# Key decay of the context tokens in a chunked recurrence, done by GpSimd

## The reference, cut to the part that the change touches

The first of two transformer blocks mixes tokens by attention and by a gated linear recurrence (4 heads of 128 features, two directions). The recurrence runs over 256 context tokens first, whose outputs aren't needed, and goes on over the 512 main tokens.

## Time and profile before

| | before |
|---|---|
| time, median of 3 runs | 1806.61 us (1806.41 to 1806.83) |
| profiled execution: its own time, and its span | 1809.84 us, 1808.1 us |
| TensorE matmul busy | 1666.6 us (92%) |
| VectorE busy | 734.8 us (41%) |
| ScalarE busy | 526.0 us (29%) |
| GpSimd busy | 131.9 us (7%) |
| 401.5 to 418 us of the span, inside the levels | TensorE 14.90, VectorE 16.50, GpSimd 0.00 of 16.5 us |

### The profile page before, as it was taken

One profiled execution on the slowest core, in us unless ns is written; L12 is line 12 of the kernel. 1 busy time (PEld: TensorE's weight loads), 2 busy tenths in 40 slices (PEclk: granted clock), 3 DMA queues, 4 the chain that ended last, 5 costly groups with the idle time before them and its releaser, 6 DMA issues. The chain is left out here.

```text
span 1808.1 us, 24864 instructions
## 1 busy us (share of the span) xinstructions
PE 1666.6 (92%) x10686; PEld 1167.7 (65%) x10686; DVE 734.8 (41%) x1091; ACT 526.0 (29%) x951; POOL 131.9 (7%) x112
## 2 busy tenths in 40 slices
PE   3989998988984999999999989998889999999997
PEld 1768887766543443444434378887776588888885
DVE  3333224889434122122221467745546333333333
ACT  3311213832231111111111343225455241423231
POOL 0011000000000000000000012214420020101010
PEclk9999999999996999999999989999999999999998
DMA  9211112036435999999999922210004142232101
GB/s 361 82 52 65 71 47 93 1 147 229 176 135 225 417 431 429 429 430 431 430 429 431 408 97 94 94 47 1 4 3 152 36 163 97 98 104 103 65 1 47
DMA packets 61718, 323.31 MB, mean 179 GB/s; under 512 B 6348, under 2 KB 6684, under 8 KB 46888
## 3 DMA queue, kind: packets, MB, share of 16 engines
q1 hardware_dynamic: 61608, 321.71, 44.5%
HBM read 315.41 MB, written 6.29 MB: 178 GB/s over the span
## 5 line engine op out<-in xcount | busy, mean ns | idle before, releaser
L1737 PE MATMUL bank<-ring,xinT 128*64 128x512 f32 x544 | 120.0, 594 | 1.7 <-ACT slot_affinity L1815 1.7
L616 DVE TENSOR_TENSOR in_w_lo<-ring,in_w_hi 128x1024 fp32r<-128x1024 f32 x32 | 42.8, 1337 | 174.0 <-ACT in_w_hi L578 173.9
L2944 DVE TENSOR_TENSOR mlp_w_lo<-ring,mlp_w_hi 128x1024 fp32r<-128x1024 f32 x60 | 74.1, 1234 | 80.8 <-ACT mlp_w_hi L2903 80.8
L255 PE MATMUL bank<-h4T_hi,mlp_w_hi 128*128 128x512 f32 (+1 forms) x288 | 105.8, 367 | 0.3 <-PEq L2730 0.3
L1737 PE MATMUL bank<-expert_slab,xinT 128*64 128x512 f32 x480 | 106.0, 594 | 0.0
L255 PE MATMUL bank<-h4T_lo,mlp_w_hi 128*128 128x512 f32 (+1 forms) x288 | 105.2, 365 | 0.0
L255 PE MATMUL bank<-h4T_hi,mlp_w_lo 128*128 128x512 f32 (+1 forms) x288 | 105.2, 365 | 0.0
L255 PE MATMUL bank<-mlp_w_hi,up_hi 128*128 128x512 f32 x256 | 100.0, 391 | 3.5 <-DVE x L2956 3.5
L255 PE MATMUL bank<-mlp_w_hi,up_lo 128*128 128x512 f32 x256 | 99.7, 389 | 0.0
L255 PE MATMUL bank<-mlp_w_lo,up_hi 128*128 128x512 f32 x256 | 99.6, 389 | 0.0
L2903 ACT ACTIVATE mlp_w_hi<-ring 128x1024 fp32r<-128x1024 f32 x60 | 63.4, 1056 | 121.1 <-PE bank L255 121.1
(11 more groups left out here) (447 smaller groups left out, 3413.9 us busy)
## 6 DMA issues: line engine op xcount, KB each, us to landing
expert_slab<-w_down SPq DMA_DIRECT2D x19, 2048.0 KB, 19.6
ring<-w_gate SPq DMA_DIRECT2D x18, 2048.0 KB, 16.4
expert_slab<-w_up SPq DMA_DIRECT2D x16, 2048.0 KB, 18.4
ring<-w_up SPq DMA_DIRECT2D x16, 2048.0 KB, 19.2
ring<-mlp_w SPq DMA_DIRECT2D x16, 2048.0 KB, 8.2
expert_slab<-w_gate SPq DMA_DIRECT2D x14, 2048.0 KB, 15.6
ring<-w_down SPq DMA_DIRECT2D x13, 2048.0 KB, 18.3
ring<-w_ada SPq DMA_DIRECT2D x12, 2048.0 KB, 10.3
```

Source lines behind the costliest of these rows:

```text
L255: mm = pe.matmul(out, x, y, start=(start and i == 0), stop=(stop and i == 2))
L616: dve.tensor_tensor(lo, slab_part(m, s, i, by_rows), hi, ALU.subtract).then_inc(w_lo, 1)
L1737: mm = pe.matmul(bank[half * H:(half + 1) * H, b, :], xin[:, 4 * r + k, (e % 2) * H:(e % 2 + 1) * H], expert_slab(m, s)[:, k, half * COLS: ...
L2944: dve.tensor_tensor(lo, slab_part(m, s, i, n is not None), hi, ALU.subtract).then_inc(w_lo, 1)
```

```diff
+    k_ctx = [m.sem(f"k_context{d}") for d in range(2)]
...
             pool.memset(norm[:, :, :], 1.0).then_inc(bias_set, 1)
+            for l, L in enumerate(LEVELS):
+                for d in range(2):
+                    qh, kh = sides[d]
+                    rows = kl[d][:, :, 0:TC].rearrange("p h (n two l) -> p h n two l", two=2, l=L)[:, :, :, kh, :]
+                    far = total(d, l).rearrange("p (h n two) -> p h n two", h=H, two=2)[:, :, 0:TC // (2 * L), qh:qh + 1]
+                    if l:
+                        pool.wait_ge(total_ready[d], l)
+                        pool.wait_ge(k_ctx[d], l)
+                    pool.tensor_tensor(rows, rows, far.to_broadcast([P, H, far.shape[2], L]), ALU.mult).then_inc(k_ctx[d], 1)
...
                     dve.wait_ge(q_side[d], l + 1)
+                    if l < 3:
+                        dve.wait_ge(k_ctx[d], l)
                 dve.tensor_tensor(total(d, l + 1), src[:, :, 0], src[:, :, 1], ALU.mult).then_inc(total_ready[d], 1)
...
             def grow_key(d, l, L):
                 qh, kh = sides[d]
-                rows = halves(kl[d], L)[:, :, kh, :]
-                far = total(d, l).rearrange("p (n two) -> p n two", two=2)[:, :, qh:qh + 1]
+                rows = kl[d][:, :, TC:TA].rearrange("p h (n two l) -> p h n two l", two=2, l=L)[:, :, :, kh, :]
+                far = total(d, l).rearrange("p (h n two) -> p h n two", h=H, two=2)[:, :, TC // (2 * L):, qh:qh + 1]
                 if l:
                     dve.wait_ge(k_side[d], l)
-                dve.tensor_tensor(rows, rows, far.to_broadcast([P, far.shape[1], L]), ALU.mult).then_inc(k_side[d], 1)
+                dve.tensor_tensor(rows, rows, far.to_broadcast([P, H, far.shape[2], L]), ALU.mult).then_inc(k_side[d], 1)
...
             dve.wait_ge(bias_in, 12 * 16)
+            dve.wait_ge(k_ctx[1], 4)
...
-                pe.wait_ge(k_side[d], nL)
+                pe.wait_ge(k_ctx[d] if c < CT else k_side[d], nL)
```

## The result

The kernel became slower. The median of four runs is 1816.30 us (1813.09 to 1817.35) against 1806.51 us (1804.93 to 1806.83) of the kernel before on the same chips; the ratio is 1.0046, with a 95% interval of 1.0029 to 1.0063, that is 5 to 11 us more.

The account below looks back on a forecast made before the run. VectorE, without gaps in the recurrence's seven levels, was taken to bound the stage. Of 7.4 us saved, 0.15 us (levels 0 and 1) and 4.3 us (levels 2 to 5) count, TensorE perhaps retaking 0.3: 4.0 us, giving 1802.6 us (1800.8 to 1805.6).

Parts of the forecast that it names:

- VectorE undisturbed: Recurrence levels: GpSimd does two 512-element steps in 3.1 us, within a level of about 6 us, without slowing VectorE.
- The gain: Recurrence key steps: each of 14 loses 0.53 us, 7.4 us in all, of which 4.0 to 4.4 us reach the end.
- earliest start of the first key step of the third level: Level 2 products need late-landing weights, so this step can't start before about 401.35, against 401.53 before.
- the sum: Recurrence stage: 0.15 us from levels 0 and 1, 4.3 us from levels 2 to 5, nothing from level 6; 4.0 to 4.4 us.
- The other side: Recurrence: GpSimd's steps hold VectorE for half of 1.53 us, adding 10.7 us, kernel near 1813 us; chance of slower 0.09.
- Later stages: Stages after the recurrence start from its end and should move with it; no separate size given.

## Why the prediction was wrong

The prediction was 1802.6 us, 4 us faster; the measured time is 1816.3 us, slower by a ratio of 1.0046.

**Main cause.** A VectorE step with two inputs in SBUF and a GpSimd step that reads SBUF exclude each other, so the moved work was added to VectorE's queue instead of running beside it. Every GpSimd product of 512 elements stretched one VectorE step, from 1.21 to between 2.07 and 2.32 us in the key and query steps: 0.86 to 1.32 us of VectorE's time for each, 13.8 us in the recurrence, against 6.4 us that the shorter key steps had saved before the last level. The difference, 7.4 us, accounts for the 7.3 us by which the stage became longer. VectorE itself needed only 0.53 us for the same 512 elements as part of a longer step. With GpSimd's products left out, no step was stretched and the kernel ran at 0.9982 of the time before; with the same products on a tile that no other instruction of the stage uses it stayed at 1.0043; with memsets in their place no step was stretched and the stage was 4.4 us shorter than before.

**The step that failed: "VectorE undisturbed".** The prediction put the time that GpSimd takes from VectorE at nothing; it was 13.8 us. It was argued from one pair of instructions in the trace of before, in which GpSimd's product took 1.53 us and VectorE's step, with two SBUF inputs, kept its 0.69 us. That pair already showed the exclusion from its other side: VectorE had started 0.07 us earlier, and it was GpSimd that waited. The same product took 1.04 us a little earlier, beside VectorE steps with one input; and VectorE's step after that pair, with one input in PSUM, was not held by the product (timeline of the kernel before, GpSimd and VectorE):

```profile
1261.64 1.04 POOL L2169 TENSOR_TENSOR g_after<-table,g_log 128x512 f32<-128x512 f32 x1 [5.00 <-PE bank L2224]
...
1266.59 0.68 DVE L2338 TENSOR_TENSOR gdn_qkT<-pair_decay_T,bank 128x512 f32<-128x512 f32 x1
```

The same trace holds the reverse order, in an early stage (timeline of the kernel before, VectorE and GpSimd):

```profile
106.98 2.12 DVE L616 TENSOR_TENSOR in_w_lo<-ring,in_w_hi 128x1024 fp32r<-128x1024 f32 x1 [4.32 <-ACT in_w_hi L578]
...
117.05 1.23 DVE L616 TENSOR_TENSOR in_w_lo<-ring,in_w_hi 128x1024 fp32r<-128x1024 f32 x1 [7.35 <-ACT in_w_hi L578]
```

```profile
106.73 1.29 POOL L561 TENSOR_TENSOR qT<-qT,table 128x512 f32<-128x512 f32 x1 [50.95 <-PE bank L521]
```

GpSimd began 0.25 us before VectorE, and the VectorE step took 2.12 us where its like took 1.23 us. So a lead of 0.07 us on one side or of 0.25 us on the other decides which engine pays, and where both have work back to back each pays in turn. The Trainium skill, page "SBUF — State Buffer", section "Who interferes with whom", states this rule: a VectorE instruction with two SBUF inputs contends with a GpSimd instruction that reads SBUF, not with one that only writes, and the order of issue decides which of the two is blocked. The traces agree: 2.07 for 1.21 us beside a product, 1.23 us beside a memset, and the engine that started second was the longer one in both pairs above. VectorE's masked copy, with its data in PSUM, ran beside a product with neither held, 1.31 us and 1.16 us.

**The gain was sized right, under one condition.** The prediction took 0.53 us off each of 14 key steps; they fell from 1.76 to 1.21 us where no product met them. It let 4.0 to 4.4 us of that reach the end of the stage, since in the second of the seven levels TensorE's gate product, a product with streamed weights, waits for those weights in any case. (Its earliest start of the first key step of the third level, 401.35 us, is 0.1 us above what its rows add up to; this changes nothing.) With memsets for the products the stage was 4.4 us shorter: 0.1 us of it had been gained at that key step, counted from the stage's start, and 4.3 us came behind it, as in the sum. With the products left out it was 2.0 us shorter, because there TensorE had the lower clock (0.50) for all of the third level's products, 7.04 for 3.92 us, and VectorE waited for them, which the prediction hadn't considered. Both are single profiled executions.

**The other side was named and given too little.** The prediction had GpSimd holding VectorE for half of each 1.53 us step, 10.7 us in all, with a time near 1813 us, and gave slower a chance of 0.09. The mechanism is the one that happened; the held time was 13.8 us. Its sum of 6.7 us more for the stage came near the measured 7.3 us in part by luck: with VectorE so late TensorE's gate products waited for no weights, so 6.4 and not 4.0 us of the saving counted, and the two errors, 3.1 us too little held and 2.4 us too little saved, nearly cancel.

**Later stages moved with the stage's end**, as forecast, as far as the trace can show it: they were 7.0 to 7.6 us late up to 1,031 us. How much of the 5 to 11 us of the whole kernel is not the stage's 7.3 us stays open; runs of the kernel before on one chip spread from 1803.24 to 1813.09 us.

## What to carry to other kernels

Before moving elementwise work from VectorE to GpSimd, look at where VectorE's inputs lie in that stretch: if its steps read two SBUF tensors, GpSimd's products take their turns in VectorE's time, at 0.86 us or more for 512 elements in this change against 0.53 us on VectorE. Work for GpSimd should write only, or run where VectorE is idle or takes an input from PSUM; holding GpSimd's products back until VectorE's masked copy out of PSUM took the ratio from 1.0046 to 1.0004, with no other change, but not below 1. To judge contention from a trace, take overlapping pairs in both orders of start, and look at both engines' durations.

## What the runs showed of the hardware

- GpSimd's hold on VectorE differs with the block length, for the same 512 elements. In the changed kernel it shrinks as the pieces grow: 1.32 us with blocks of one token, 1.11 with two, 0.97 with four, 0.86 us with blocks of 32 or 64. On a tile apart it was 0.85 us with blocks of one and two, 1.09 us with four, and 0.85 us again with 64; why is open. The shortest products in the profiles took 1.06 us (beside the masked copy) and 1.12 us (in the changed kernel), so a product's span is longer than its hold.
- A VectorE step of 96 elements beside GpSimd waits like a long one: two of them took 1.34 us in place of 0.41 us.
- After a wait of about 3 us for weights TensorE ran for a while at its lower clock, but not on the same work in each kernel. Before the change, behind a wait of 2.73 us, the gate product took 3.56 us and the level products 3.93 us; with the products left out, behind 2.98 us, 2.50 and 7.04 us; with memsets, behind 3.28 us, 2.76 and 4.67 us. The second cost VectorE its lead. What decides it no run here shows.
